# Final RMSNorm of a hybrid Mamba-2 and mixture-of-experts step: the sums of squares on ScalarE instead of VectorE

**Profiler page.** One profiled execution on the slowest core, in us unless ns is written; L12 is line 12 of the kernel. 1 busy time (PEld: TensorE's weight loads), 2 busy tenths in 40 slices (PEclk: granted clock), 3 DMA queues, 4 the chain that ended last, 5 costly groups with the idle time before them and its releaser, 6 DMA issues.

```text
span 1384.5 us, 16456 instructions
## 1 busy us (share of the span) xinstructions
PE 1267.4 (92%) x6346; PEld 567.2 (41%) x6346; DVE 439.0 (32%) x1211; ACT 286.3 (21%) x665; POOL 90.9 (7%) x117
## 2 busy tenths in 40 slices
PE   4899997269987999999999999999999999999995
PEld 3688886255443333333333333333333333333332
DVE  2665549876264211112111111111211112111117
ACT  1322244844011111011110111101111011111101
POOL 1000017551001000000000000000000000000000
PEclk9999999589997999999999999999999999999998
DMA  9968698752745999999999999999999999999992
GB/s 313 365 244 290 245 310 297 258 193 81 259 181 188 425 427 428 429 428 429 428 429 428 429 429 428 429 427 429 429 428 429 428 428 428 428 429 428 430 428 94
DMA packets 70698, 500.24 MB, mean 361 GB/s; under 512 B 6027, under 2 KB 25227, under 8 KB 44898
## 3 DMA queue, kind: packets, MB, share of 16 engines
q1 hardware_dynamic: 63942, 483.11, 84.6%
q0 software_dynamic: 4384, 15.18, 3.5%
q10 hardware_dynamic: 2340, 1.54, 0.4%
HBM read 488.86 MB, written 11.28 MB: 361 GB/s over the span
## 4 chain that ended last, share of the span: by engine, by line
PE 65%; DMA 23%; DVE 7%; issue 2%; SPq 1%; ACT 1%; DVEq 0%; ACTq 0%
PE PGU L829 32%; PE PS L829 28%; DMA BIG<-in_moe_w_gate_up 18%; DMA U<-bc_d 3%; PE PGU L1173 2%; DMA BIG<-in_ada_w 1%; DVE PS L1389 1%; PE PS L864 1%; PE PS L1195 1%; DVE U L1384 1%; DMA out_new_ssm_sample<-U 1%; ACT U L808 1%; PE PS L1147 1%; DVE BIG L1384 1%; SPq L298 1%
## 5 line engine op out<-in xcount | busy, mean ns | idle before, releaser
L829 PE MATMUL PGU<-BIG,SZr 128*64 128x512 f32 (+1 forms) x2112 | 483.7, 596 | 16.2 <-DMA BIG<-in_moe_w_gate_up 16.0
L829 PEld LDWEIGHTS PGU<-BIG,SZr 128*64 128x64 f32 (+1 forms) x2112 | 152.8, 138 | 334.5 <-issue 301.8
L829 PE MATMUL PS<-BIG,U 128*64 128x512 f32 (+1 forms) x1088 | 233.9, 577 | 6.7 <-DVE U L1432 3.2
L1601 DVE TENSOR_SCALAR SZr<-PGU 128x512 f32<-128x512 f32 x32 | 22.1, 692 | 590.9 <-PE PGU L829 590.9
L829 PEld LDWEIGHTS PS<-BIG,U 128*64 128x64 f32 x1088 | 74.8, 137 | 141.5 <-issue 132.0
L785 ACT COPY SZr<-PS 64x512 f32<-64x512 f32 x64 | 37.1, 580 | 378.2 <-PE PS L1147 275.8
L829 PE MATMUL PS<-XBr,U 128*64 128x512 f32 (+1 forms) x460 | 103.2, 560 | 0.9 <-DVE U L1554 0.9
L829 PE MATMUL PS<-U,BIG 128*128 128x264 f32 (+1 forms) x448 | 94.5, 370 | 1.5 <-ACT SZr L672 1.5
L1590 DVE TENSOR_TENSOR XBr<-XBr,PS 128x512 f32<-128x512 f32 x64 | 41.1, 684 | 163.8 <-PE PS L829 163.8
L804 ACT ACTIVATE SZr<-SZr 128x512 f32<-128x512 f32 x32 | 20.2, 630 | 336.5 <-DVE SZr L1601 336.5
L829 PE MATMUL PGU<-U,BIG 128*128 128x264 f32 x384 | 88.2, 388 | 0.2 <-ACT SZr L672 0.2
(11 more groups left out here) (296 smaller groups left out, 971.0 us busy)
## 6 DMA issues: line engine op xcount, KB each, us to landing
BIG<-in_moe_w_gate_up SPq DMA_DIRECT2D x128, 2048.0 KB, 22.4
BIG<-in_moe_w_down SPq DMA_DIRECT2D x64, 2048.0 KB, 21.1
BIG<-in_ada_w SPq DMA_DIRECT2D x5, 4096.0 KB, 14.0
BIG<-in_ssd_w_in SPq DMA_DIRECT2D x5, 4096.0 KB, 20.0
U<-bc_d SPq DMA_DIRECT2D x8, 1024.0 KB, 7.9
BIG<-in_ssd_w_out SPq DMA_DIRECT2D x2, 4096.0 KB, 14.4
U<-in_state_ssm SPq DMA_DIRECT2D x10, 512.0 KB, 8.2
out_new_ssm_sample<-U POOLq DMA_DIRECT2D x10, 512.0 KB, 5.6
```

What stands on the lines that cost most here:

```text
L829: return t_.matmul(out, lhsT, rhs, start=start, stop=stop)
L1601: v.tensor_scalar(gg, flat[:, 0::2], LIMIT, None, ALU.min).then_inc(S["d_g"], 1)
```

**Starting point.**

| what | value |
|---|---|
| median of 3 runs | 1387.48 us (1383.99 to 1388.75) |
| the profiled execution: its own time | 1386.21 us |
| the profiled execution: span of the profile | 1384.5 us |
| PE (TensorE) busy | 1267.4 us, 92% |
| DVE (VectorE) busy | 439.0 us, 32% |
| ACT (ScalarE) busy | 286.3 us, 21% |

**Computes.**

```python
def rmsnorm(x, g):
    xf = x.astype(jnp.float32)
    y = xf * lax.rsqrt(jnp.mean(xf * xf, axis=-1, keepdims=True) + EPS)
    return y.astype(x.dtype) * g

def trunk(x, c, ...):
    for i in range(DEPTH):                       # DEPTH = 1
        ...
        x = x + g2 * moe(h, i, p)
    return rmsnorm(x, p['final_norm_w']), ...
```

**Modification.** ScalarE now squares `acc` with an accumulated output and then takes the root; VectorE no longer squares. `ss_ok` is counted up by VectorE's add, and `y_rows_out` waits on it as well.

```diff
@@ ScalarE, behind the loop over experts
             for t in range(3):
-                root(8 + t, 5 + t, 1)
+                R = ROWS[t]
+                wait("ss_ok", 5 + t)
+                link(a.activation(h2[0:R, t, :], acc[0:R, t, :], ACT.Square, accum_out=st[0:R, 8 + t:9 + t]))
+                a.activation(st[:, 8 + t:9 + t], st[:, 8 + t:9 + t], ACT.Sqrt, bias=st[:, 15:16], scale=1.0 / D)\
+                 .then_inc(S["rt3_ok"], 1)
@@ VectorE
             def y_rows_out(t):
                 R = ROWS[t]
                 wait("rt3_ok", 5 + t)
+                dve.wait_ge(S["ss_ok"], 5 + t)
                 link(v.reciprocal(st[0:R, 8 + t:9 + t], st[0:R, 8 + t:9 + t]))
@@
-                link(v.tensor_tensor(acc[0:R, t, :], acc[0:R, t, :], h2[0:R, t, :], ALU.add))
-                v.tensor_tensor_reduce(h2[0:R, t, :], acc[0:R, t, :], acc[0:R, t, :], 1.0, 0.0, ALU.mult, ALU.add,
-                                       st[0:R, 8 + t:9 + t]).then_inc(S["ss_ok"], 1)
+                v.tensor_tensor(acc[0:R, t, :], acc[0:R, t, :], h2[0:R, t, :], ALU.add).then_inc(S["ss_ok"], 1)
```

**Predicted.** VectorE was taken to set the end after the experts; three passes off it (3.45 us), less waits for ScalarE at the first and last tile, save 2.85, from 1387.48 to 1384.6; predicted 1384.7 us, range 1382.3 to 1387.3.

**Outcome.** Change in run time: -0.22%.

| | before | after |
|---|---|---|
| median of 22 runs each | 1387.78 us (1383.99 to 1392.11) | 1384.96 us (1379.41 to 1390.13) |
| ratio after / before | | 0.9978, 95% interval 0.9968 to 0.9988 |
| profiled execution: span | 1384.5 us | 1380.9 us |
| DVE busy | 439.0 us | 436.2 us |
| ACT busy | 286.3 us | 289.7 us |

The kernel became faster by 0.22% (0.12% to 0.32%), about 3.1 us of 1387.8, with an interval from 1.7 to 4.4 us; the two medians differ by 2.82 us. The tail shrank by 3.11 us in the two profiled executions. Their spans differ by 3.6 us; what the tail leaves of that is mostly the 0.45 us by which the changed kernel's execution reached its tail earlier. That is small beside the several microseconds by which executions differ ahead of the tail, as told further down.

The account below looks back on a forecast made before the run.

Parts of the forecast that it names:

- Within 0.3%: Whole kernel: the outcome that the time changes by no more than 0.3% either way, given chance 0.74.
- the places of the waits: Last 18 us: ScalarE's work is hidden except at the two ends; VectorE waits 0.35 to 0.4 us at the first.
- the largest term of the sum: Work after the experts: three squaring passes leave VectorE, 1.15 us each, 3.45 us with three alike.
- The first tile: First output tile: the 1.28 us table load probably lands between square and root, so VectorE waits 0.35 to 0.4 us.
- the gain without that load: Work after the experts: with no table load between first square and root, the saving would be 3.3 us.
- The middle tile: Second of three output tiles: ScalarE's pass, taken as 1.2 us with the reading of the sum, is hidden.
- The last tile: Third output tile: sums ready near 1376.3 us, square and root end at 1377.95, last product begins near 1378.15.
- The way to a slower kernel: After the experts: Square and Sqrt evict each other's table every tile, ScalarE sets the end, about 1388.2 us; slower, chance 0.05.
- The stores: End of kernel: the 512 KB store, issued near 1377.7 us, moves data for about 2 us and is not last.

**Why the prediction was right, and which of its terms was off.**

**The cause.** Behind the loop over experts VectorE's chain of work sets the end, and the three squaring passes stood in it. Moving them to ScalarE shortened the stretch from the first product with the final banks to the issue of the last store from 15.42 to 12.31 us, 3.11 us. This agrees with the measured ratio of 0.9978 (0.9968 to 0.9988), about 3.1 us with an interval from 1.7 to 4.4. With the squares left out on both engines this stretch took 11.62 us, so VectorE's release is worth 3.80 and ScalarE's lateness costs 0.69.

**The forecast of 1384.7 us, 2.85 saved.** The median was 1384.96, in the range of 1382.3 to 1387.3. "Within 0.3%" held for the measured gain, 0.22%, though its interval, 0.12% to 0.32%, reaches just past that bound. That the two medians differ by 2.82 us, so near to the forecast, is partly luck: the stretch that the change acts on gained 3.11. The direction, the size to about a tenth and the places of the waits were right; the largest term of the sum was too small.

**The term that was too small: the passes on VectorE.** The prediction took 3.45 us for the three, 1.15 each, read from the start of a pass to the start of what follows. They were worth 3.80, 1.27 each. Putting the last tile's pass back alone cost 1.02 net of the 0.23 of waiting that it took away, 1.25. The step that failed is the measure: start to next start of the pass alone. In these traces an instruction of VectorE that does not wait for its forerunner starts 0.08 us before that one ends (the changed kernel's add runs from 1367.76 to 1368.98, the next product starts at 1368.90), while one that waits for it by a semaphore starts 0.03 to 0.04 after the end (the former add ended at 1369.42, its pass started at 1369.46). The pass needed its add finished; the product or reciprocal that now follows the add doesn't, so this gap of 0.12 went with each pass. The measure that fits is the distance from the add to the next instruction that stays, with the pass (2.41) and without (1.14).

**The first tile.** It was forecast that the square-root table load, which before ran while ScalarE was idle, would land between the first square and its root and hold VectorE for 0.35 to 0.4 us. The load moved from 1364.17 to 1370.18, and VectorE lost 0.45 (1.59 against 1.14 from add to reciprocal). With the table loaded ahead, by one small root before the tiles, the loss was gone and the stretch took 11.87 instead of 12.31. The prediction put the gain without that load at 3.3 us, though its own terms give 3.2 to 3.25 (2.85 and 0.35 to 0.4); it was 3.55, again by the size of the passes.

The kernel before could have told where the load would go. In an earlier norm ScalarE squares at 333.75, the load stands at 334.41, and the root follows at 335.70.

In the Trainium skill, "ScalarE: Activation LUTs", section "What ACT_TABLE_LOAD costs", a switch of table is 1283 ns of load and about 1380 ns of drain. The load agrees with the trace, 1.28 us. The drain doesn't show here: between the reading of the sum and the root lay 1.30 us with the load in between (1370.17 to 1371.47) and 0.03 with the load moved away (1372.72 to 1372.75), a cost of 1.27. The measurement decides.

**The middle tile.** That its square would be hidden held. With each square done twice, 1.17 us more per tile, the stretch grew by 2.37 and not by 3.5, and the middle reciprocal did not wait.

**The last tile.** The prediction had 1.85 us from the sums being ready to the last output product. It took 1.72 (1375.72 to 1377.44): the square with its reading came to 1.15 (1.06, and a reading of 0.18 that begins 0.10 before the square's end), against the 1.2 taken, and the handovers to 0.02 to 0.04 each. Only 0.23 us of this was lost, as VectorE had the output product of tile 1 to do meanwhile. The forecast's sum leaves 0.2 to 0.25 for this loss, and that it came out so is partly luck: it took ScalarE's way 0.13 too long, and VectorE's own way beside it 0.12 too long, by the same mis-sized pass. In the Trainium skill, "ScalarE: Activation LUTs", section "What ACT_TABLE_LOAD costs", an activation with immediate scale and bias takes 186 + 0.833 N ns, by which 1024 columns are estimated at 1039 ns; the trace agrees with 1.04 to 1.06 us.

**The way to a slower kernel.** It was that squares and roots evict each other's table in every tile. They don't: one load stands in the whole stretch, and both later roots follow the reading of their sum with 0.03 and 0.04 us between. Part of this could be read before the change: from 307.70 to 326.90 us ScalarE in the kernel before runs exponentials and squares in turn, and no load stands between them. The forecast's sum for this way, 1388.2 us, raised the square from 1.2 to 1.5 for two of the three tiles; with all three it is near 1388.5.

**The stores.** The forecast that the 512 KB store of tile 1 would not be last held: it ended near 1379.3, before the small one at 1379.5 moved its data. It moved for some 1.5 us and not for the 2 that were taken, which changed nothing. Both kernels end 2.2 us after the last issue.

**What to carry to other kernels.**

Here a pass moved off the engine that sets the end gave back its own time and the handover that it needed, 1.27 us and not 1.15; read such a pass as the distance between its neighbours with and without it, not as its duration. The new engine's pass was free only at the middle tile, where the first engine had other work meanwhile, so look at the first and the last tile, where there is least of it. When a function is put ahead of another on ScalarE, look where the table load goes: one small activation given while the engine is idle takes it off the path, here 0.44 us.

**What the runs showed of the hardware that was not expected.**

- A VectorE pass over 8 rows of 1024 takes 1.21 us and one over 128 rows 1.22 to 1.23; ScalarE's square takes 1.06 for 8 rows and 1.04 to 1.06 for 128. On VectorE the pass over 8 rows held up the tail by 1.25 us, nearly as much as the 1.27 of a full tile.
- In the changed kernel ScalarE ran Square behind the expert loop, whose last table load is that of its Sigmoid (at 1305.0 us), and again behind Sqrt, with no table load of its own; the load came only ahead of the first Sqrt, at 1370.18.
- Reading out the accumulated sum is an instruction of its own on both engines, 0.18 to 0.19 us on ScalarE and 0.07 to 0.08 on VectorE.
- In three executions compared, the expert loop repeats within 0.7 us in 899, and the time at which it is reached differs by 8.2 us. A change of 0.2% in the tail is so read from the tail, and confirmed by many runs.
